# The start of a decoder kernel: the first opening over six groups in half units, loads from two queues, constants and table first

## The diff under test

The opening of `up1` now covers six groups: the four of iteration 0 and the first two of iteration 1, in twelve half units of four tiles. `FIRST` lists them: for chunks 0 to 3 and again for 4 to 7, six halves each. Each half has its own load, its own rounding on ScalarE and its own subtraction on VectorE. The matmuls of a half are ordered XH·wh, XL·wh, XH·wl, with separate waits for each. The squares of the norm and their sums are put among the halves. The first two chunks of H are issued by ScalarE's queue after the first vectors, and the other loads by SyncE's. VectorE writes its constants before it primes semaphores; ScalarE waits for the first constant only, runs one small activation, and primes after it. GpSimd's loads of constants wait for the last chunks of H instead of the second pair. The same tiles are multiplied with the same chunks, and the number of matmuls is unchanged.

```diff
@@ -306,7 +306,8 @@
         s_ev = sem("s_ev")
 
         s_in, s_in2, s_cst = sem("s_in"), sem("s_in2"), sem("s_cst")
-        s_first, s_first_hi, s_first_lo = sem("s_first"), sem("s_first_hi"), sem("s_first_lo")
+        s_first = [sem(f"s_first{u}") for u in range(6)]
+        s_first_hi, s_first_lo = sem("s_first_hi"), sem("s_first_lo")
         s_h0 = [sem(f"s_h0_{i}") for i in range(1 + DC // 2)]
         s_ms = sem("s_ms")
         s_rel, s_bias = sem("s_rel"), sem("s_bias")
@@ -322,6 +323,11 @@
         s_sp2, s_r2 = sem("s_sp2"), sem("s_r2")
         LO_POOL = {3}
 
+        FIRST = [half for k in (0, 4) for half in (
+            [(0, g, k) for g in range(4)], [(0, g, k + 1) for g in range(4)],
+            [(1, g, k + j) for g in (0, 1) for j in (0, 1)], [(0, g, k + 2 + j) for g in (0, 1) for j in (0, 1)],
+            [(0, g, k + 2 + j) for g in (2, 3) for j in (0, 1)], [(1, g, k + 2 + j) for g in (0, 1) for j in (0, 1)])]
+
         def turn(st, it, u):
 
             return it * (len(st.units) // SLOTS) + (st.u0 + u) // SLOTS
@@ -331,6 +337,9 @@
             eng.wait_ge(s_pe[u % SLOTS], turn(st, it, u) + 2)
 
         def group_done(eng, st, it, g):
+            if st is up1 and (st.opening(it) or isinstance(it, int) and it == 1 and g < 2):
+                unit_done(eng, st, 1, 1)
+                return
             unit_done(eng, st, it, len(st.units) - 1 if st.opening(it) else st.unit_of[g])
 
         def group(st, it, g):
...
+            u, b = h // 2, h % 2
+            it, g, k = FIRST[h][0]
+            if u >= SLOTS:
+                eng.wait_ge(s_lo[u % SLOTS], turn(up1, 0, u) + 1)
+            dst = raw[u % SLOTS][:, 4 * b:4 * b + 4, :]
+            if u % 3 == 0:
+                src = up1.weights[it].rearrange("p (g k) m -> p g k m", g=4)[:, :, k, :]
+            else:
+                dst = dst.rearrange("p (g k) m -> p g (k m)", g=2)
+                src = up1.weights[it].rearrange("p (g k) m -> p g (k m)", g=4)[:, g:g + 2, k * P:(k + 2) * P]
+            eng.dma_start(dst, src).then_inc(s_raw[u % SLOTS] if b else s_first[u], 16)
+
+        def first_hi(eng, h):
+
+            u, b, s, k = h // 2, h % 2, h // 2 % SLOTS, turn(up1, 0, h // 2)
+            if b:
+                eng.wait_ge(s_raw[s], (k + 1) * 16)
+            else:
+                eng.wait_ge(s_first[u], 16)
+                eng.wait_ge(s_pe[s], k + 1)
+            eng.activation(WH[s][:, 4 * b:4 * b + 4, :], raw[s][:, 4 * b:4 * b + 4, :], ACT.Copy).then_inc(
+                s_hi[s] if b else s_first_hi, 1)
+
+        def first_hi_done(eng, h):
+
+            if h % 2:
+                eng.wait_ge(s_hi[h // 2 % SLOTS], turn(up1, 0, h // 2) + 1)
+            else:
+                eng.wait_ge(s_first_hi, h // 2 + 1)
+
+        def first_lo(eng, h):
+
+            b, s = h % 2, h // 2 % SLOTS
+            first_hi_done(eng, h)
+            eng.tensor_tensor(WL[s][:, 4 * b:4 * b + 4, :], raw[s][:, 4 * b:4 * b + 4, :],
+                              WH[s][:, 4 * b:4 * b + 4, :].bitcast(F32), ALU.subtract).then_inc(s_lo[s] if b else s_first_lo, 1)
+
+        def first_lo_done(eng, h):
+
+            if h % 2:
+                eng.wait_ge(s_lo[h // 2 % SLOTS], turn(up1, 0, h // 2) + 2)
+            else:
+                eng.wait_ge(s_first_lo, h // 2 + 1)
 
         def load_keys(eng, u):
 
@@ -397,7 +452,11 @@
                             load_opening(eng, st, u)
                 if st is gqk0:
                     continue
-                with eng.Fori(int(st.wide is not None), st.iters) as it:
+                if st is up1:
+                    for u in (2, 3):
+                        eng.wait_ge(s_lo[u], turn(st, 1, u) + 1)
+                        eng.dma_start(raw[u][:, :, :], st.weights[1, :, st.at[u]:st.at[u] + TILES, :]).then_inc(s_raw[u], 16)
+                with eng.Fori(2 if st is up1 else int(st.wide is not None), st.iters) as it:
                     for u, tiles in enumerate(st.units):
                         s, n = u % SLOTS, len(tiles)
 
@@ -444,7 +503,7 @@
 
             def opening():
 
-                for u in range(U):
+                for u in range(2 if st is up1 else 0, U):
                     split(eng, kind, st, 1, u)
                     if "wide" in hooks:
                         hooks["wide"].among(eng, kind, u)
...
                 mm.then_inc(s_pe[u], 1)
+
+        def multiply_first(eng, n):
+
+            for h, tiles in enumerate(FIRST):
+                s, at = h // 2 % SLOTS, 4 * (h % 2)
+                outs = [bank[(up1.banks if it else up1.wide)[g]][:, 0:TM] for it, g, _ in tiles]
+                first_hi_done(eng, h)
+                for i, (_, _, k) in enumerate(tiles):
+                    eng.wait_ge(s_xh, n.x0 + k + 1)
+                    eng.matmul(outs[i], WH[s][:, at + i, :], XH[:, k, :], start=k == 0, stop=False)
+                for i, (_, _, k) in enumerate(tiles):
+                    eng.wait_ge(s_xl, n.x0 + k + 1)
+                    eng.matmul(outs[i], WH[s][:, at + i, :], XL[:, k, :], start=False, stop=False)
+                first_lo_done(eng, h)
+                for i, (_, _, k) in enumerate(tiles):
+                    mm = eng.matmul(outs[i], WL[s][:, at + i, :], XH[:, k, :], start=False, stop=k == DC - 1)
+                if h % 2:
+                    mm.then_inc(s_pe[s], 1)
 
         def psum(st, it, g):
 
@@ -569,9 +641,12 @@
 
             if st.wide is not None:
                 n = st.norm
-                multiply_opening(eng, st, n)
-                multiply_unit(eng, st, 1, 0, ahead=True)
-                multiply_unit(eng, st, 1, 1, ahead=True)
+                if st is up1:
+                    multiply_first(eng, n)
+                else:
+                    multiply_opening(eng, st, n)
+                    multiply_unit(eng, st, 1, 0, ahead=True)
+                    multiply_unit(eng, st, 1, 1, ahead=True)
                 n.pe(eng)
                 eng.wait_ge(s_cst, 16)
                 multiply_unit(eng, st, 1, 2, ahead=True, mid=n.spread)
@@ -699,9 +774,6 @@
                         add(eng, c)
                 if kind == "dve" and u == 2:
                     o.inverse(eng)
-                if kind == "act" and u < 2 and o is n1:
-                    for c in range(4 * u, 4 * u + 4):
-                        square(eng, c)
                 if kind == "act" and u == 2:
                     o.root(eng)
                 if kind == "act" and u == 3:
@@ -3853,27 +3925,59 @@
 
             if kind == "act":
                 n1.high(eng, 0)
-                eng.wait_ge(s_first, 16)
-                eng.activation(WH[0][:, 0:TILES:2, :], raw[0][:, 0:TILES:2, :], ACT.Copy).then_inc(s_first_hi, 1)
+                first_hi(eng, 0)
                 n1.high(eng, 1)
-                eng.wait_ge(s_raw[0], 16)
-                eng.activation(WH[0][:, 1:TILES:2, :], raw[0][:, 1:TILES:2, :], ACT.Copy).then_inc(s_hi[0], 1)
+                first_hi(eng, 1)
+                first_hi(eng, 2)
+                n1.high(eng, 2)
+                n1.high(eng, 3)
+                first_hi(eng, 3)
+                first_hi(eng, 4)
+                first_hi(eng, 5)
+                n1.square(eng, 0)
+                n1.square(eng, 1)
+                n1.high(eng, 4)
+                n1.high(eng, 5)
+                first_hi(eng, 6)
+                first_hi(eng, 7)
+                n1.square(eng, 2)
+                n1.square(eng, 3)
+                n1.high(eng, 6)
+                n1.high(eng, 7)
+                first_hi(eng, 8)
+                first_hi(eng, 9)
+                n1.square(eng, 4)
+                n1.square(eng, 5)
+                first_hi(eng, 10)
+                first_hi(eng, 11)
+                n1.square(eng, 6)
+                n1.square(eng, 7)
             if kind == "dve":
                 n1.low(eng, 0)
-                eng.wait_ge(s_first_hi, 1)
-                eng.tensor_tensor(WL[0][:, 0:TILES:2, :], raw[0][:, 0:TILES:2, :], WH[0][:, 0:TILES:2, :].bitcast(F32),
-                                  ALU.subtract).then_inc(s_first_lo, 1)
+                first_lo(eng, 0)
                 n1.low(eng, 1)
-                eng.wait_ge(s_hi[0], 1)
-                eng.tensor_tensor(WL[0][:, 1:TILES:2, :], raw[0][:, 1:TILES:2, :], WH[0][:, 1:TILES:2, :].bitcast(F32),
-                                  ALU.subtract).then_inc(s_lo[0], 1)
-            for u in range(1, SLOTS):
-                for c in (2 * u, 2 * u + 1):
-                    if kind == "act":
-                        n1.high(eng, c)
-                    if kind == "dve":
-                        n1.low(eng, c)
-                split(eng, kind, stages[0], 0, u)
+                first_lo(eng, 1)
+                first_lo(eng, 2)
+                n1.low(eng, 2)
+                n1.low(eng, 3)
+                first_lo(eng, 3)
+                first_lo(eng, 4)
+                first_lo(eng, 5)
+                n1.low(eng, 4)
+                n1.low(eng, 5)
+                first_lo(eng, 6)
```

(51 more changed lines are left out.)

## What the kernel has to compute

```python
def rmsnorm(x, g):
    xf = x.astype(jnp.float32)
    y = xf * lax.rsqrt(jnp.mean(xf * xf, axis=-1, keepdims=True) + EPS)
    return (y * g.astype(jnp.float32)).astype(x.dtype)

def swiglu(x, w_in, w_out):
    gu = x @ w_in
    return (jax.nn.silu(gu[..., :D_FF]) * gu[..., D_FF:]) @ w_out
...
def first_block(x, meta_tokens, norm_gains, ffn_w_in, ffn_w_out, a_w_in, a_conv_w, a_conv_b, a_gate_b,
              a_w_out, b_w_in, b_f_bias, b_lb_raw, b_g_norm, b_w_out):
...
    h = jnp.concatenate([meta, x], axis=1)
...
        h = h + 0.5 * rmsnorm(swiglu(rmsnorm(h, gn[0]), ffn_w_in[i, 0], ffn_w_out[i, 0]), gn[1])
        u = rmsnorm(h, gn[2])
...
            y = mlstm_mixer(u, a_w_in[j], a_conv_w[j], a_conv_b[j], a_gate_b[j], a_w_out[j])
...
        h = h + rmsnorm(y, gn[3])
        h = h + 0.5 * rmsnorm(swiglu(rmsnorm(h, gn[4]), ffn_w_in[i, 1], ffn_w_out[i, 1]), gn[5])
    return h[:, N_META:]
```

## Where the time went without the edit

| | us |
|---|---|
| median of 3 runs | 1262.94 (1261.09 to 1262.97) |
| the profiled execution's own time | 1261.96 |
| its span in the profile | 1260.2 |
| TensorE busy with matmuls | 1236.6 (98%) |
| VectorE busy | 885.3 (70%) |
| ScalarE busy | 762.4 (60%) |
| GpSimd busy | 280.8 (22%) |
| granted TensorE clock, mean | 0.998 of full speed |

### One profiled run, no edit

One profiled execution on the slowest core, in us unless ns is written; L12 is line 12 of the kernel. 1 busy time (PEld: TensorE's weight loads), 2 busy tenths in 40 slices (PEclk: granted clock), 3 DMA queues, 4 the chain that ended last, 5 costly groups with the idle time before them and its releaser, 6 DMA issues.

```text
span 1260.2 us, 28597 instructions
## 1 busy us (share of the span) xinstructions
PE 1236.6 (98%) x10498; PEld 1210.7 (96%) x10498; DVE 885.3 (70%) x1622; ACT 762.4 (60%) x1278; POOL 280.8 (22%) x240
## 2 busy tenths in 40 slices
PE   7999999999999999999999999999999999999997
PEld 7999999998999999999999989999999989999997
DVE  5866556887687765587787456787776797877654
ACT  5544444598554444468876676666665576766642
POOL 0000000010000000028876320344530131444400
PEclk9999999999999999999999999999999999999999
DMA  7655466465356556746647234965576525666473
GB/s 234 204 178 168 138 173 186 137 194 143 104 165 205 185 161 183 209 134 210 194 151 194 71 98 137 228 195 184 167 200 207 172 68 168 184 187 183 138 201 107
DMA packets 87804, 212.53 MB, mean 169 GB/s; under 512 B 19429, under 2 KB 34085, under 8 KB 87600
## 3 DMA queue, kind: packets, MB, share of 16 engines
q1 hardware_dynamic: 85536, 204.60, 53.7%
q0 software_dynamic: 1632, 6.46, 2.2%
q10 hardware_dynamic: 560, 0.44, 0.1%
HBM read 208.41 MB, written 3.06 MB: 168 GB/s over the span
## 4 chain that ended last, share of the span: by engine, by line
PE 85%; DVE 5%; ACT 5%; issue 2%; DMA 2%; POOL 1%; SPq 0%; DVEq 0%; ACTq 0%; POOLq 0%
PE bank L552 21%; PE bank L554 21%; PE bank L553 21%; PE bank L3005 2%; PE bank L3006 2%; PE bank L3007 2%; PE bank L1653 1%; PE bank L3140 1%; ACT wh L415 1%; PE bank L1655 1%; PE bank L1654 1%; PE bank L525 1%; DVE wl L420 1%; PE bank L529 1%; PE bank L526 1%
## 5 line engine op out<-in xcount | busy, mean ns | idle before, releaser
L415 ACT ACTIVATE wh<-raw 128x1024 fp32r<-128x1024 f32 (+3 forms) x423 | 407.2, 970 | 335.7 <-PE bank L554 283.8
L420 DVE TENSOR_TENSOR wl<-raw,wh 128x1024 fp32r<-128x1024 f32 (+3 forms) x353 | 386.9, 1101 | 143.3 <-ACT wh L415 142.7
L552 PE MATMUL bank<-XH,wh 128*128 128x256 f32 (+1 forms) x1448 | 410.7, 284 | 1.3 <-DVE XL L992 1.2
L554 PE MATMUL bank<-XH,wl 128*128 128x256 f32 (+1 forms) x1448 | 410.2, 283 | 0.0
L553 PE MATMUL bank<-XL,wh 128*128 128x256 f32 (+1 forms) x1448 | 410.0, 283 | 0.0
L552 PEld LDWEIGHTS bank<-XH,wh 128*128 128x128 f32 x1448 | 273.4, 189 | 2.2 <-DVE XL L992 1.4
L554 PEld LDWEIGHTS bank<-XH,wl 128*128 128x128 f32 x1448 | 273.7, 189 | 0.0
L553 PEld LDWEIGHTS bank<-XL,wh 128*128 128x128 f32 x1448 | 272.2, 188 | 0.0
L420 POOL TENSOR_TENSOR wl<-raw,wh 128x1024 fp32r<-128x1024 f32 x70 | 168.7, 2420 | 268.9 <-ACT wh L415 268.8
L552 PE MATMUL bank<-AH,wh 128*128 128x256 f32 (+1 forms) x704 | 198.7, 282 | 0.0
L554 PE MATMUL bank<-AH,wl 128*128 128x256 f32 (+1 forms) x704 | 198.5, 282 | 0.0
(11 more groups left out here) (398 smaller groups left out, 2250.0 us busy)
## 6 DMA issues: line engine op xcount, KB each, us to landing
raw<-in_w_up SPq DMA_DIRECT2D x175, 512.0 KB, 4.1
raw<-in_w_down SPq DMA_DIRECT2D x64, 384.0 KB, 3.4
raw<-in_w_down SPq DMA_DIRECT2D x64, 320.0 KB, 3.3
raw<-in_w_gvz SPq DMA_DIRECT2D x32, 512.0 KB, 4.5
raw<-in_w_gout SPq DMA_DIRECT2D x16, 512.0 KB, 4.7
raw<-in_w_gqk SPq DMA_DIRECT2D x12, 512.0 KB, 4.2
raw<-in_w_mv SPq DMA_DIRECT2D x8, 512.0 KB, 4.8
raw<-in_w_mqk SPq DMA_DIRECT2D x8, 512.0 KB, 4.8
```

The lines of the kernel that those rows point to most:

```text
L415: eng.activation(WH[s][:, 0:n, :], raw[s][:, 0:n, :], ACT.Copy).then_inc(s_hi[s], 1)
L420: eng.tensor_tensor(WL[s][:, 0:n, :], raw[s][:, 0:n, :], WH[s][:, 0:n, :].bitcast(F32), ALU.subtract).then_inc(s_lo[s], 1)
L552: eng.matmul(out, WH[s][:, i, :], xh, start=start, stop=False)
L554: mm = eng.matmul(out, WL[s][:, i, :], xh, start=False, stop=stop)
```

## A guess before measuring

TensorE was taken to bound the kernel, so only an earlier first matmul counts: 6.92 to about 5.5 us, 1.4 at best, 1.2 taken. From about 1262.3 us that gave 1261.2, range 1259.6 to 1263.2.

## Timing with the edit

The kernel needs nearly the same time, 0.2% less.

| | before | with the change |
|---|---|---|
| median of 19 runs, us | 1262.26 (1260.68 to 1266.81) | 1259.72 (1258.29 to 1261.09) |
| span of the profiled execution, us | 1260.2 | 1257.9 |
| TensorE busy, us | 1236.6 | 1235.8 |
| first matmul at, us | 6.92 | 5.60 |
| sum-of-squares matmuls at, us | 27.40 | 25.92 |

The ratio of the times is 0.998, with an interval of 0.9974 to 0.9987: 2.54 us by the medians, 1.6 to 3.3 us by the interval. Measured again later, the two kernels were 1.86 us apart (1261.69 and 1259.83), so the 2.54 is itself not sharp.

A forecast was written before the change was run, and what follows sets the result against it.

The forecast's parts named there:

- The chain at the start: Before the first matmul: XH from 4.4 us, high half from 4.8, first matmul about 5.5 instead of 6.92; 1.4 us at best.
- the launch order: At the start: ScalarE's table load runs before the priming, while the loads land, instead of waiting until 3.76 us for VectorE's constants.
- taking VectorE's low half off the path: Before the first matmul: TensorE need not wait for VectorE's low half; 6.92 minus 6.09, 0.8 us.
- The fear that priming behind the table load would hold ScalarE up: At the start: ScalarE's priming, behind three DMA issues and the table load, ends late; only 0.8 us or less is left.
- The step that failed: Opening, 8 to 14 us: TensorE busy all 6.00 us, so rearranging behind the first matmul wins nothing unless that comes earlier.
- the sum: Whole kernel: gain only from the earlier first matmul, 1.4 us at best, 1.2 taken, from about 1262.3 to 1261.2 us.
- within 0.2%: Whole time: changed by no more than 0.2% either way, 80%; faster by more 17%, slower by more 3%.
- that single term: Start of the kernel: the earlier first matmul, taken as 1.2 us, 0.1% of the whole.
- The way to a slower kernel: ScalarE's start: two more issues, table load and priming in sequence put XH after 5.05 us, first halves starve TensorE; 1263.8 us.
- That six groups would not starve: After the first matmul: six groups need fewer bytes per matmul than four, loads at 356 GB/s, so no starving expected.

## Looking back

### Why the prediction was right in its direction and range, and short on the size

**The main cause.** TensorE, the engine of the matrix products, is busy for 98% of the span, and its first matmul moved from 6.92 to 5.60 us. These 1.32 us reach the end whole, and they are the largest part of the gain, which was 2.54 us between the medians of the first pair of measurements and 1.86 between those of a later pair. Across five kernels, the change and four variants of it with other openings or launch orders, first matmuls from 5.32 to 6.83 us went with medians of 1259.41 to 1260.92 us: 1.51 us on both sides. Making every half of the opening wait for VectorE's low weights again started TensorE at 6.36 instead of 5.60, and the time was 1260.38 instead of 1259.72.

**The chain at the start.** Forecast were XH (the high part of the first activations) at 4.4 us, the high half of the first weights at 4.8 and the first matmul at 5.5, 1.4 us earlier at best, with 1.2 taken. The trace shows 4.46, 4.89 and 5.60. The two parts, the launch order and taking VectorE's low half off the path, both count, and they don't add up simply. Keeping the change but putting the old order of constants, priming and table back moved the start to 6.83 us, because the table load then waited behind the first activation's wait for H and began at 4.40, while putting only the low half back moved it to 6.36. The Trainium skill gives 1283 ns for a table load (ScalarE: Activation LUTs, What ACT_TABLE_LOAD costs); the traces show 1.28 us each time, and with the change it ends at 3.49, before H has landed. The fear that priming behind the table load would hold ScalarE up did not come true: ScalarE waited 0.76 us for H.

**The step that failed.** The prediction said that the opening before had no hole, so that rearranging work behind the first matmul wins nothing. That was read from one execution, and from its window of 8 to 14 us. In it the second unit's low weights were ready only 0.3 us before TensorE wanted them. In a second trace of the same kernel the weights landed about 1.2 us later, and TensorE stood for 0.75 us from 12.51 to 13.26. Stretches from the first matmul to the norm's sum took 20.48 and 21.52 us in the two traces of before, and 19.41 to 20.77 in five traces with six groups, none with a wait of TensorE in it. The same shows in the times: with the six groups kept and the start back at 6.83 us, within 0.09 of before, the kernel measured 1260.92 us against 1261.74, although the interval of that ratio (0.9981 to 1.0) reaches up to no difference.

It doesn't take six groups, though. With the opening over four groups kept, and only the launch order and the queue of the first two chunks of H as in the change, the second unit's weights were issued at 2.81 us instead of 3.82, its low part was ready 0.67 us before its use, and no wait of TensorE followed; the kernel measured 1260.50 us against 1261.74, 1.24 less for a start only 0.51 earlier. The median less the first matmul is 1254.02 to 1254.19 us in all five changed kernels. For the kernel before it is 1254.82 on the chip on which four of them were measured, 1254.77 and 1254.40 in two measurements on another, 1255.34 in the first. So the kernel before lost 0.2 to 1.2 us beside its late start, and the sum lacked this term. That late landings in the opening are its cause is seen in one of two traces and is not shown for the medians: that execution took 1262.32 us, 1.00 above the median of its ten.

**What stays open.** 1.32 and about 0.7 leave some 0.5 of the 2.54 us, and none of the 1.86. The first pair of traces shows a step of 0.8 us between 555 and 795 us, at a weight load that landed late in the trace of before; TensorE then waited 0.5 us for ScalarE. A second trace of before was 0.7 us shorter there, and the five changed kernels spread over 0.9 us in it; the two traces of before took 240.58 and 239.86 us, those with the change 239.75 and 239.28. Mostly this is chance of single executions; whether a part of it hangs on the kernel can't be told from eight traces. The same holds for the size of the starving term: how often it strikes was not counted.

**The range.** 1259.6 to 1263.2 us held 1259.72, barely, and that by its width and not by its sum: the forecast was a gain of 1.2 us, and 2.54 came. (It counted from about 1262.3, which is the mean of the three runs of before; less 1.2 that is 1261.1, a tenth under the 1261.2 forecast.) The 80% on "within 0.2%" leaned on that single term; the measured ratio of 0.998 lies on the border itself. The way to a slower kernel, 1263.8 us by ScalarE's extra issues and the table load one after another, didn't come: the issues stood at 1.20 and 1.68 us, the table load at 2.21, and all were done before H landed at 4.46. The issues from ScalarE were no gain either. With H back on SyncE's queue XH came at 3.31 and the first matmul 0.28 us earlier. That six groups would not starve held in five traces.

### What to carry to other kernels

Where one engine is busy from its first instruction to the last, the moment of its first instruction is a term of the time at full price, here 1.51 us for 1.51: find which waits end last ahead of it, put tables and constants into the shadow of the first loads, and let it begin on the operands that are ready first. Look at margins as well as at holes: a split that was ready 0.3 us before its use in one trace here left a hole of 0.75 us in the next, when its load landed 1.2 us later. A difference of a microsecond between two traces needs a second trace of each kernel before it is given a cause. And it helps to put several variants side by side: time less the start of the busy engine is one number for the five changed kernels, and the kernel that stands off from it has another cost.

### What the runs showed of the hardware

The automatic table load of ScalarE started only after the wait of the activation it belongs to: in the changed kernel with the old launch order at 4.40 us, released by the load of H, although VectorE's last constant, for which ScalarE waits ahead of it, was written by 3.69 us. In the kernel before, where H had landed sooner, it began at 3.76. A dummy activation of the same table, of 0.20 us, moved it to 2.21.

Issuing the first two chunks of H from ScalarE's queue instead of SyncE's brought nothing in the changed kernel: with all first loads on one queue the first matmul came at 5.32 us instead of 5.60, and the time was 1259.41 us against 1259.72, less than these runs can tell apart. The Trainium skill says that loads issued by several engines share the same 16 DMA engines and save only issue time (DMA: Bandwidth & Descriptors, Issuing engines are not separate DMA queues); the traces agree as far as they go: without an H load ahead of them the first weights were issued by SyncE at 0.76 us instead of 1.23, and their rounding began no sooner for it, at 4.89 instead of 4.59.

After its first matmul TensorE ran at one matmul of 272 columns per 0.227 us, which is the 1.2 GHz level, for 2.8 to 5.9 us in seven of the eight traces, and then at one per 0.126 us. In the eighth, the second of before, the pace was still slow when TensorE ran out of work at 12.51 us, 5.6 after its start, and fast from 13.49 on. It was idle before the start in all traces, and both traces of the changed kernel, with starts at 5.60 and 5.64 us, had different rises, at about 10.5 and 11.6 us; each microsecond of the slow phase costs about 0.45 us (0.101 of every 0.227). The Trainium skill says that the rise isn't tied to the start of the kernel and varies from run to run (TensorE: Matmul & The Clock Gate, Part 1), and these two traces agree. Whether the rise 2.8 us after the start, seen once in the one-queue kernel, was such chance was not tried again.
